# SSD scan, SSD outputs and RWKV output in one block, with the RWKV group norm in steps over all channel tiles

## The edit

The three blocks become one, `mixer_outputs`. The work of the RWKV output is a class `RwkvOutput` with a generator for each engine; it is cut into 36 pieces that are dealt out over 27 slots: one behind each of 9 steps of the scan, and two in each of the 9 chunks of the outputs. (`Aside`, which was there before, does the dealing: a `turn` runs the pieces that are due by that slot.) All four channel tiles are held at once, and their loads are issued first in the block. Means are taken by units of 384 columns. The variance product has the squares as its stationary operand and two columns of the block matrix as the moving one, so that the variances of all tokens and heads lie in one 128x72 tile. Root and reciprocal are taken of that tile alone; it is transposed, and products with a selection matrix spread it over the channels again, 512 columns at a time. Gain and shift move from VectorE to ScalarE, bonus and gate from GpSimd to VectorE. In the SSD outputs the transposes of a chunk go ahead of the next chunk's state products, VectorE's gating of a chunk goes ahead of the next chunk's sums, and the SiLU is called two chunks ahead behind the root. The first loads of the SSD outputs are issued during the scan.

```diff
+class RwkvOutput:
...
+    UNITS = NJ_A * NSEG
+    WIDE = NJ_A * T // 512
+    TURN = UNITS + 8
+    SPREAD = TURN + 2
+    PIECES = SPREAD + WIDE + 5
+
...
+        self.y = s.sb("y", [P, 2, NJ_A, T])
+        self.gate = s.sb("gate", [P, 2, T])
+        self.rs, self.rT = s.sb("rs", [P, NJ_A * NT * 2]), s.sb("rT", [NJ_A * NT * 2, P])
+        self.pick = s.sb("pick", [NJ_A * NT * 2, NJ_A * NT, P])
+        self.bank = [s.ps(f"bank{i}") for i in range(2)]
...
+    def ready(self, j):
+
+        return -(-(j + 1) * T // 512)
+
+    def sync(self, sp):
+        d, y = self.d, self.y
+        rows = lambda j: slice(j * P, (j + 1) * P)
+        for j in range(NJ_A):
+            for n in range(2):
+                sp.dma_start(y[:, n, j], d["YD"][n][rows(j), :]).then_inc(self.y_in[j], 16)
+            if j == 0:
+                for dst, name in ((self.par, "rw_gn"), (self.bdm, "bd_mean"), (self.ident, "ident")):
+                    sp.dma_start(dst[:], d[name]).then_inc(self.par_in, 16)
+        for j in range(2):
+            sp.dma_start(self.gate[:, j], d["GATE"][rows(j), :]).then_inc(self.gate_in[j], 16)
+        yield
+        for p in range(1, self.PIECES - 1):
+            j = p - self.UNITS - 3
+            if 0 <= j < NJ_A:
+                sp.wait_ge(self.varied, j + 1)
+                sp.dma_start(y[:, 1, j], d["BONUS"][rows(j), :]).then_inc(self.bonus_in[j], 16)
+            for j in range(NJ_A):
+                if p == self.SPREAD + self.ready(j) + 3:
+                    sp.wait_ge(self.gated, j + 1)
+                    sp.dma_start(d["YT"][rows(j), :], y[:, 0, j]).then_inc(self.y_out, 16)
+                    if j + 2 < NJ_A:
+                        sp.dma_start(self.gate[:, j % 2], d["GATE"][rows(j + 2), :]).then_inc(self.gate_in[j + 2], 16)
+            yield
+        sp.wait_ge(self.y_out, 16 * NJ_A)
+        yield
+
...
+        n = NJ_A * NT * 2
+        pool.wait_ge(self.par_in, 48)
+        pool.tensor_copy(self.pick[:].rearrange("p t (h k) -> p (t h) k", h=2), self.ident[0:n, 0:n].unsqueeze(2).broadcast_to([n, n, HD])
+                         ).then_inc(self.pick_made, 1)
...
+    def tensor(self, pe):
+        y, bank = self.y, self.bank
+        pe.wait_ge(self.par_in, 48)
+        yield
+        for p in range(1, self.PIECES):
+            u = p - 1
+            if u < self.UNITS:
+                j, q = divmod(u, NSEG)
+                pe.wait_ge(self.summed, j + 1)
+                if u >= 2:
+                    pe.wait_ge(self.cent, u - 1)
+                pe.matmul(bank[u % 2][:, 0:SEG], self.bdm[:], y[:, 0, j, q * SEG:(q + 1) * SEG], start=True, stop=True).then_inc(self.mean, 1)
+            j = p - self.UNITS - 2
+            if 0 <= j < NJ_A:
+                pe.wait_ge(self.squared, j + 1)
+                if j == 0:
+                    pe.wait_ge(self.cent, self.UNITS)
+                for t in range(NT):
+                    at = 2 * (NT * j + t)
+                    last = pe.matmul(bank[0][:, at:at + 2], y[:, 1, j, t * P:(t + 1) * P], self.bdm[:, 0:P:HD], start=True, stop=True)
+                last.then_inc(self.varied, 1)
+            if p == self.TURN:
+                pe.wait_ge(self.inv, 1)
+                pe.transpose(bank[1][0:NJ_A * NT * 2, 0:P], self.rs[:], self.ident[:]).then_inc(self.turned, 1)
+            w = p - self.SPREAD
+            if 0 <= w < self.WIDE:
+                pe.wait_ge(self.rT_made, 1)
+                pe.wait_ge(self.pick_made, 1)
+                if w >= 2:
+                    pe.wait_ge(self.normed, w - 1)
+                for b in range(4):
+                    last = pe.matmul(bank[w % 2][:, b * P:(b + 1) * P], self.pick[:, 4 * w + b, :], self.rT[:], start=True, stop=True)
+                last.then_inc(self.spread, 1)
+            yield
+
+    def scalar(self, act):
+        y = self.y
+        act.wait_ge(self.eps_set, 1)
+        act.wait_ge(self.par_in, 48)
+        yield
+        for p in range(1, self.PIECES):
+            j, v = divmod(p - 5, NSEG)
+            if v == 0 and 0 <= j < NJ_A:
+                act.wait_ge(self.cent, NSEG * (j + 1))
+                act.activation(y[:, 1, j], y[:, 0, j], ACT.Square).then_inc(self.squared, 1)
+            if p == self.TURN - 2:
+                act.wait_ge(self.varied, NJ_A)
+                act.activation(self.rs[:], self.bank[0][:, 0:NJ_A * NT * 2], ACT.Sqrt, bias=self.epsc[:, 0:1]).then_inc(self.root, 1)
+            if p == self.TURN + 1:
+                act.wait_ge(self.turned, 1)
+                act.activation(self.rT[:], self.bank[1][0:NJ_A * NT * 2, 0:P], ACT.Copy).then_inc(self.rT_made, 1)
+            for j in range(NJ_A):
+                if p == self.SPREAD + self.ready(j) + 1:
+                    act.wait_ge(self.normed, self.ready(j))
+                    act.activation(y[:, 0, j], y[:, 0, j], ACT.Identity, bias=self.par[:, 1, j:j + 1], scale=self.par[:, 0, j:j + 1]
+                                   ).then_inc(self.aff, 1)
+            yield
+
+    def vector(self, dve):
+        y, bank = self.y, self.bank
+        yield
+        for p in range(1, self.PIECES):
+            u = p - 1
+            if u < self.UNITS and u % NSEG == 0:
+                j = u // NSEG
+                dve.wait_ge(self.y_in[j], 32)
+                dve.tensor_tensor(y[:, 0, j], y[:, 0, j], y[:, 1, j], ALU.add).then_inc(self.summed, 1)
+            if 0 < u <= self.UNITS:
+                j, q = divmod(u - 1, NSEG)
+                part = y[:, 0, j, q * SEG:(q + 1) * SEG]
+                dve.wait_ge(self.mean, u)
+                dve.wait_ge(self.summed, j + 1)
+                dve.tensor_tensor(part, part, bank[(u - 1) % 2][:, 0:SEG], ALU.subtract).then_inc(self.cent, 1)
+            if p == self.TURN - 1:
+                dve.wait_ge(self.root, 1)
+                dve.reciprocal(self.rs[:], self.rs[:]).then_inc(self.inv, 1)
+            w = p - self.SPREAD - 1
+            if 0 <= w < self.WIDE:
+                part = y[:, 0].rearrange("p j t -> p (j t)")[:, 512 * w:512 * (w + 1)]
+                dve.wait_ge(self.spread, w + 1)
+                dve.wait_ge(self.cent, self.UNITS)
+                dve.wait_ge(self.squared, NJ_A)
+                dve.tensor_tensor(part, part, bank[w % 2][:], ALU.mult).then_inc(self.normed, 1)
+            for j in range(NJ_A):
+                if p == self.SPREAD + self.ready(j) + 2:
+                    dve.wait_ge(self.aff, j + 1)
+                    dve.wait_ge(self.bonus_in[j], 16)
+                    dve.tensor_tensor(y[:, 0, j], y[:, 0, j], y[:, 1, j], ALU.add).then_inc(self.bonus, 1)
+                    dve.wait_ge(self.bonus, j + 1)
+                    dve.wait_ge(self.gate_in[j], 16)
+                    dve.tensor_tensor(y[:, 0, j], y[:, 0, j], self.gate[:, j % 2], ALU.mult).then_inc(self.gated, 1)
+            yield
+
+
...
+def mixer_outputs(nc, d, keep):
...
+    SLOTS = NT + 2 * NT
...
+        other = RwkvOutput(nc, d, stack)
+        block = stack.enter_context(nc.Block())
+        aside = lambda program: Aside(program, other.PIECES, SLOTS)
...
+            side = aside(other.sync(sp))
+            side.turn()
             load(0)
             load(1)
+            for _ in range(NT - 1):
+                side.turn()
             for c in range(NT):
+                side.turn()
                 if c + 2 < NT:
                     sp.wait_ge(pe_o, c + 1)
                     sp.wait_ge(act_z, c + 1)
...
+            for n in range(2 * NX):
+                r, j = n // NX, n % NX
+                last = pe.transpose(off[:, n // 4, n % 4 * P:(n % 4 + 1) * P], st[:, r, 0, j * P:(j + 1) * P], ident[:])
+            last.then_inc(fin_turned, 1)
+            side.turn()
+            for _ in range(NT - 1):
+                side.turn()
             for c in range(NT):
-                if c + 1 < NT:
-                    offs(c + 1)
+                if c == 0:
+                    offs(0)
                 pe.wait_ge(dve_y.sem, dve_y.at("a1", c))
+                if c:
+                    pe.wait_ge(dve_y.sem, dve_y.at("yg", c - 1))
                 for n in range(NX):
                     last = pe.transpose(turn[:, n // 4, n % 4 * P:(n % 4 + 1) * P], yt[:, n * P:(n + 1) * P], ident[:])
                 last.then_inc(pe_t, 1)
+                if c + 1 < NT:
+                    offs(c + 1)
+                side.turn()
                 pe.wait_ge(act_s.sem, act_s.at("sq", c))
                 if c:
                     pe.wait_ge(act_s.sem, act_s.at("root", c - 1))
                 for n in range(NX):
                     last = pe.matmul(ms[:, 0:P], ones[:], sq[:, n, :], start=n == 0, stop=n == NX - 1)
                 last.then_inc(pe_m, 1)
+                side.turn()
+            side.finish()
 
...
                 act_s.done(act.activation(rt[:], ms[:, 0:P], ACT.Sqrt, bias=epsc[:, 0:1], scale=1.0 / D_C), "root")
+                if c + 2 < NT:
+                    silu(c + 2)
+                side.turn()
+            act.wait_ge(fin_out, 16)
```

(203 more changed lines are left out.)

1 line of the change is left out of this document (removed).

## The program it belongs to

```python
def ssd_chunked(x, dt, a, bh, ch, s0):
    ...
    def step(s, inp):
        st, dec = inp
        return dec[..., None, None] * s + st, s
    s_fin, s_prev = lax.scan(step, s0, (jnp.moveaxis(chunk_states, 1, 0), jnp.moveaxis(chunk_decay, 2, 0)))
    s_prev = jnp.moveaxis(s_prev, 0, 1)
    y_off = jnp.einsum('bclhn,bchpn,bhcl->bclhp', cc, s_prev, jnp.exp(acs))
    return (y_diag + y_off).reshape(bsz, t, h, p), s_fin

def ssd_mixer(z, xbc, dt_f, dt_b, s0, conv_w, conv_b, dt_bias, a_log, d_skip, norm_g):
    ...
    yg = y.reshape(bsz, t, D_C) * jax.nn.silu(z.astype(F32))
    yn = yg * lax.rsqrt(jnp.mean(yg * yg, axis=-1, keepdims=True) + RMS_EPS) * norm_g

def rwkv7_mixer(...):
    ...
    m = jnp.mean(y_sum, axis=-1, keepdims=True)
    var = jnp.mean(jnp.square(y_sum - m), axis=-1, keepdims=True)
    yn = ((y_sum - m) * lax.rsqrt(var + GN_EPS_A)).reshape(bsz, t, D_A) * gn_g + gn_b
    out = (yn + (bonus * vh).reshape(bsz, t, D_A)) * g
```

## Where the time went without the edit

| | |
|---|---|
| time, median of 3 runs | 4958.94 us (4958.14 to 4966.42) |
| the profiled execution's own time | 4968.62 us |
| its span in the profile | 4966.9 us |
| TensorE busy (matmul) | 4210.8 us, 85% |
| VectorE busy | 2510.3 us, 51% |
| ScalarE busy | 1672.4 us, 34% |
| GpSimd busy | 480.1 us, 10% |

### Profiler output for the unedited kernel

The page is one execution under the profiler, slowest core; times in us unless marked ns, Lnnn a source line. Parts: engine busy times, 40 slices in busy tenths (PEclk is TensorE's granted clock), DMA queues, the critical chain, the costliest instruction groups (busy, mean ns, idle before and its releaser), DMA issues. The chain is left out here.

```text
span 4966.9 us, 88570 instructions
## 1 busy us (share of the span) xinstructions
PE 4210.8 (85%) x38868; PEld 3322.8 (67%) x38868; DVE 2510.3 (51%) x3084; ACT 1672.4 (34%) x2080; POOL 480.1 (10%) x411
## 2 busy tenths in 40 slices
PE   4599999999956897999527999739999999999980
PEld 1599999999954665888413444637777777777760
DVE  2400154444463554555651233266666666666658
ACT  0211133333333553233410000115555555555540
POOL 0300011111101111101010000000010010010004
PEclk7699999999987998899868999659999999999995
DMA  8522233333346674332227122338888888888866
GB/s 321 201 67 67 71 105 114 112 110 108 95 134 210 227 230 144 82 94 71 89 105 272 68 76 77 137 137 290 290 297 305 290 300 302 291 300 301 290 225 254
DMA packets 607465, 901.59 MB, mean 182 GB/s; under 512 B 155026, under 2 KB 376494, under 8 KB 580574
## 3 DMA queue, kind: packets, MB, share of 16 engines
q1 hardware_dynamic: 566348, 807.84, 47.5%
q10 hardware_dynamic: 31524, 50.42, 3.1%
q0 software_dynamic: 9216, 37.75, 3.1%
HBM read 748.77 MB, written 147.11 MB: 180 GB/s over the span
## 5 line engine op out<-in xcount | busy, mean ns | idle before, releaser
L2802 DVE TENSOR_TENSOR ex_lo<-moe_raw,ex_hi 128x2048 fp32r<-128x2048 f32 x384 | 879.9, 2292 | 409.4 <-ACT ex_hi L2738 409.3
L2738 ACT ACTIVATE ex_hi<-moe_raw 128x2048 fp32r<-128x2048 f32 x384 | 735.4, 1915 | 572.2 <-PE ex_bank L2680 354.4
L794 PE MATMUL feat_acc<-proj_hH,feat_wH 128*128 128x384 f32 x2112 | 717.5, 340 | 17.6 <-DVE feat_wL L763 10.4
L794 PE MATMUL feat_acc<-proj_hH,feat_wL 128*128 128x384 f32 x2112 | 708.1, 335 | 0.0
L794 PE MATMUL feat_acc<-proj_hL,feat_wH 128*128 128x384 f32 x2112 | 708.0, 335 | 0.0
L2277 PE MATMUL op_acc<-op_w,op_yT 128*128 128x512 f32 x1152 | 496.6, 594 | 48.6 <-DMA op_w<-in_w_out 48.6
L2277 PEld LDWEIGHTS op_acc<-op_w,op_yT 128*128 128x128 f32 x1152 | 219.6, 191 | 325.3 <-issue 325.3
L794 PEld LDWEIGHTS feat_acc<-proj_hH,feat_wH 128*128 128x128 f32 x2112 | 397.9, 188 | 23.7 <-DVE feat_wL L763 10.8
L763 DVE TENSOR_TENSOR feat_wL<-proj_raw,feat_wH 128x1024 fp32r<-128x1024 f32 (+1 forms) x88 | 106.7, 1214 | 578.3 <-ACT feat_wH L731 578.1
L794 PEld LDWEIGHTS feat_acc<-proj_hL,feat_wH 128*128 128x128 f32 x2112 | 398.0, 188 | 0.0
L794 PEld LDWEIGHTS feat_acc<-proj_hH,feat_wL 128*128 128x128 f32 x2112 | 397.7, 188 | 0.0
(11 more groups left out here) (469 smaller groups left out, 6242.8 us busy)
## 6 DMA issues: line engine op xcount, KB each, us to landing
moe_raw<-in_w_gate SPq DMA_DIRECT2D x256, 512.0 KB, 6.6
moe_raw<-in_w_up SPq DMA_DIRECT2D x256, 512.0 KB, 9.1
moe_raw<-in_w_down SPq DMA_DIRECT2D x256, 512.0 KB, 6.7
md_slab<-in_w_mod SPq DMA_DIRECT2D x64, 1024.0 KB, 5.5
proj_raw<-in_w_in SPq DMA_DIRECT2D x86, 512.0 KB, 3.8
mod_slab<-in_w_mod SPq DMA_DIRECT2D x8, 4096.0 KB, 30.9
scratch_FEAT<-feat_out ACTq DMA_DIRECT2D x43, 576.0 KB
op_w<-in_w_out SPq DMA_DIRECT2D x4, 4096.0 KB, 26.0
```

The lines of the kernel that those rows point to most:

```text
L794: last = pe.matmul(acc[n % 2][:, g, 0:SEG], a[:, part, t, :], b[:, k, cols], start=k == 0 and j == 0, stop=k == KT - 1 and j == 2)
L2738: act.activation(hi[:, n % NS], raw[:, n % NRAW], ACT.Copy).then_inc(hi_made, 1)
L2802: dve.tensor_tensor(lo[:, n % NS], raw[:, n % NRAW], hi[:, n % NS], ALU.subtract).then_inc(lo_made, 1)
```

## A guess before measuring

The three serial blocks set the end, with VectorE the merged block's fullest engine: scan about 43 us plus outputs 96 give 139 in place of 239, 100 us less, so 4859 us, 8 times in 10 between 4843 and 4884.

## Timing with the edit

Run time went down by 1.8%.

The kernel takes 4872.09 us in the median of 4 runs (4867.74 to 4877.61) against 4958.54 (4954.60 to 4966.42) for the kernel before: a ratio of 0.9824, 95% interval 0.9807 to 0.9841, or 86.5 us less. The profiled execution of after took 4867.74 us, its span is 4865.9 us. The forecast was 4859 us with a range of 4843 to 4884.

What follows compares the result with a forecast made beforehand.

Steps and rivals of the forecast that it cites:

- The stretch is on the path that sets the end: From 2382 us to the output projection's first load: 239.4 us, claimed to lie on the path that sets the end.
- The reciprocals of 29 us shrink to below 1 us: RWKV output on VectorE: 29 us of full reciprocals become one of 72 columns, below 1 us.
- VectorE gets 27 us of added work: Merged block: five passes (sum, centring, scaling, bonus, gate) over four tiles add 27 us on VectorE.
- The scan is bound by VectorE and goes to 43 us: SSD scan: VectorE-bound (26 of 32 us), so sums and centring, 8 x 1.36 us, lengthen it to about 43 us.
- The wait for the first chunk's loads disappears: Behind the SSD scan: the wait for the first chunk's loads was to disappear; no size given.
- Most of the 16 us of VectorE work in the outputs goes into 34 us of idle, 5 us more: SSD outputs with their end, 91.5 us before: 16 us of VectorE work enter, mostly into idle, giving 96.
- The strongest way to the other side, slots of 9 us by waits across engines: SSD chain: in-order queues make slots 9 us, not some 5; 27 take 243 us, time 4963; slower given 0.02.

## Afterwards

### Why the prediction was right, and where its sum was off

The main cause of the 86.5 us: the RWKV output, which ran alone for 113 us behind the SSD work, needs much less time of its own in its new form (59 us), and part of what is left is hidden beside the SSD work. The stretch from the scan's first transposes to the output projection's first load fell from 237.6 to 153.1 us, by 84.4. With the new form run behind the SSD work, nothing but its loads overlapped, it was 174.5 us: that is 63.0 of the 84.4 us, 54.1 of them in the RWKV output (28.5 are its reciprocals, and 14 come from its first sum, which no longer waits behind the end of the SSD work for its loads). The overlap gave 21.4 us more.

- *The stretch is on the path that sets the end.* Right: it lost 84.4 us and the kernel 86.5.
- *The reciprocals of 29 us shrink to below 1 us.* Right, 0.60 us. How much that matters was not seen in full: with full reciprocals put back into the overlapped kernel the stretch grew by 25.3 us, about as much as the overlap gives (21.4).
- *VectorE gets 27 us of added work.* Right: 32.9 us (116.5 in the merged block, 83.6 in the SSD part before), of which 5.6 are time in which additions were held up by GpSimd (below).
- *The scan is bound by VectorE and goes to 43 us.* Nearly right: 43.4 us from the first transposes to the first state product, about 45 counted from the same point as the forecast's 43. 3.8 us of it are one such hold-up, which the forecast did not have.
- *The wait for the first chunk's loads disappears.* Right: the kernel that runs the RWKV output last needs 29.9 us from the transposes to the first state product, where the kernel before needed 36.5. With 2.3 us from the outputs (87.7 to 85.4) this is the SSD part's 8.9 us.
- *Most of the 16 us of VectorE work in the outputs goes into 34 us of idle, 5 us more.* This is the term that was mis-sized: the outputs with their end took 109.7 us in place of 96, 18 more than the 91.5 of before. The time came out inside the range since the range was wide enough for this, not since the outputs were foreseen. Two things did not fit into the idle time. The variance products, 36 with a 128x128 stationary operand for two columns each, keep TensorE 11.4 us in two chunks; the sum had no term for them. With 4 products in place of the 36 the two chunks took 20.5 us in place of 26.5, of which up to 3.3 may be the clock: the same instructions took 23.2 us in another execution, at a granted clock of 0.85 where it had been 0.74. Bonus and gate come in the later chunks, where VectorE is then 87% busy; with their 12.7 us left out these chunks took 6.3 us less. Together that is 9 to 12 of the 13.7 us by which the outputs missed the forecast, if the two add up.
- *The strongest way to the other side, slots of 9 us by waits across engines.* It did not happen: the longest chunk, the one with the variance products, took 14.5 us for its two slots, against 8.4 us for a chunk before (2432.16 to 2499.21 for eight), and the 27 slots filled 148 us and not 243.

What stays open: whether the two savings add up when both are made; whether the variance products themselves brought the clock down in their chunks; and what each part of the new form gives alone. In the 54 us of the RWKV output the reciprocals' 28.5 us and the 14 us of the earlier start are read from rows; no run undid either in the kernel that runs the RWKV output last, nor the single load in place of two, nor the move of bonus and gate off GpSimd.

### What to carry to other kernels

Before work is moved beside another chain, make it small: a quantity that is the same for 64 channels should be rooted and inverted once and spread by products. The new form as a whole was worth more here than the overlap (63.0 against 21.4 us), and the compact reciprocal alone about as much as the overlap. An engine's idle share in a chain is not room for new work: price each piece by the engine that is fullest in the chunks where it lands, TensorE in one part of this block and VectorE in the other. To learn what an overlap gives, deal the same instructions out behind the chain and compare. And when a stretch of one trace is set against that of another, compare first the parts that the edit does not touch: here such a part, of 25 us, differed by 3.3 us.

### What the runs showed of the hardware

A VectorE addition of two SBUF operands took longer while GpSimd worked, as if it stood still. The timeline of after, on both engines:

```profile
2378.62 4.85 POOL L1610 COPY ro_pick<-ro_ident 72x4608 f32<-72x4608 f32 x1 [6.14 <-DMA ro_ident<-in_ident]
...
2379.50 5.18 DVE L1681 TENSOR_TENSOR ro_y<-ro_y 128x1152 f32<-128x1152 f32 x1
```

The addition takes 1.35 us elsewhere; here it ends at 2384.68, which is 1.21 us behind the end of the GpSimd copy at 2383.47. Three bonus additions that begin during a GpSimd multiplication took 1.65, 2.25 and 1.98 us in place of 1.36, and end likewise 1.21 or 1.22 us behind it. The Trainium skill, "SBUF — State Buffer", section "Who interferes with whom", states that a VectorE instruction with two SBUF inputs contends with a GpSimd instruction that reads SBUF; the 5.18 us against 1.35 agree. In this block it cost VectorE some 5.6 us in all (3.8, 0.3, 0.9 and 0.6).

A product of two moving columns is no cheap one. The 36 variance products showed as 72 matmuls and 72 weight loads, and each weight load took 186 to 337 ns; run alone, behind the SSD work, the products took 13.0 us, at a granted clock of 0.60 in these 13 us.

The clock of one stretch differs between executions. In the changed kernel TensorE worked without a gap from 2441.20 to 2447.60 us, in the chunks with the variance products, at a granted clock of 0.50, the lower of its two levels (1.2 GHz). Over both chunks it was 0.74, and they took 26.5 us; in an execution at 0.85, of a kernel that differs only behind these chunks, the same instructions took 23.2 us.
